# Attention sums: products on v per key chunk, half of the adds on another engine

### What does this kernel compute?

```python
q = (_rmsnorm(cq, q_norm) @ w_uq)...            # 8 heads of 64 + 32 (rotary) rows
for i in range(S // Q_BLOCK):  # causal sweep, keys restricted to the prefix
    s = jnp.einsum('bhqd,bhkd->bhqk', q[:, :, s0:e], k[:, :, :e]) * scale
    p = jax.nn.softmax(jnp.where(mask, s, neg), axis=-1)
    outs.append(jnp.einsum('bhqk,bhkd->bhqd', p, v[:, :, :e]))
```

### What does the change do?

- The product on v (`pvs`) becomes one step for each chunk of keys, two matmuls (one for each head of the pair), in place of one step for each four chunks, eight matmuls.
- P tiles are given back chunk by chunk.
- Of each pair the second head's adds (`padd`) are made by GpSimd; the first head's stay on VectorE. This holds for tiles 1 to 3, as tile 0 has none.
- The diagonal's pieces come in the order (0), (1, 3), (2) in place of (1, 3), (2), (0); the full-width add of piece 0 is still the last one.
- The table of orders, banks and slots is new for all engines, over the whole program. It is left out below.

```diff
@@ -74,7 +74,7 @@
     return PASSES[p][2][s] <= 4 and p != "s0"
 
 
-DIAGONAL = (((1, 128), (3, 384)), ((2, 256),), ((0, 0),))
+DIAGONAL = (((0, 0),), ((1, 128), (3, 384)), ((2, 256),))
 DIAG_AT = {}
 for _g, _pieces in enumerate(DIAGONAL):
     _col = 0
@@ -578,21 +578,22 @@
@@ -578,21 +578,22 @@
 
             heads, keys = (2 * p, 2 * p + 1), 4 * t
             bank(("pvs", t, p, 0), ("oput", t, p))
-            for g in range(t):
-                for kc in range(4 * g, 4 * g + 4):
-                    for hh in heads:
-                        bank(("score", t, hh, kc), ("exp", t, hh, kc))
-                        pe("score", t, hh, kc)
-                        hold("mb", "P", t, hh, kc)
-                        act("exp", t, hh, kc)
-                        if kc == 1:
-                            hold("ma", "part", t, hh)
-                        if kc:
-                            dve("padd", t, hh, kc)
-                pe("pvs", t, p, g)
-                for kc in range(4 * g, 4 * g + 4):
-                    for hh in heads:
-                        drop(("P", t, hh, kc), ("pvs", t, p, g), ("padd", t, hh, max(kc, 1)))
+            for kc in range(keys):
+                for hh in heads:
+                    bank(("score", t, hh, kc), ("exp", t, hh, kc))
+                    pe("score", t, hh, kc)
+                    hold("mb", "P", t, hh, kc)
+                    act("exp", t, hh, kc)
+                    if kc == 1:
+                        hold("ma", "part", t, hh)
+                    if kc:
+                        (pool if hh % 2 else dve)("padd", t, hh, kc)
+                pe("pvs", t, p, kc)
+                for hh in heads:
+                    if kc == 1:
+                        drop(("P", t, hh, 0), ("pvs", t, p, 0), ("padd", t, hh, 1))
+                    if kc:
+                        drop(("P", t, hh, kc), ("pvs", t, p, kc), ("padd", t, hh, kc))
             for g, pieces in enumerate(DIAGONAL):
                 for hh in heads:
                     bank(("score", t, hh, keys + pieces[0][0]), ("dexp4", t, hh, g))
@@ -602,27 +603,32 @@
                     act("dexp4", t, hh, g)
                     for d, _ in pieces:
                         dve("mask", t, hh, d)
+                for d, _ in pieces:
+                    pe("pvs", t, p, keys + d)
+                if g and t:
+                    for hh in heads:
+                        for d, _ in pieces:
+                            (pool if hh % 2 else dve)("padd", t, hh, keys + d)
+                        drop(("Pd", t, hh, g), *[(w, t, x, keys + d) for d, _ in pieces for w, x in (("pvs", p), ("padd", hh))])
             for hh in heads:
                 drop(("q", t, hh), *[("score", t, hh, kc) for kc in range(keys + 4)])
             if p < 3:
                 for hh in heads:
                     query(hh + 2)
             if t:
-                for d in (1, 3, 2, 0):
-                    for hh in heads:
-                        if d == 0:
-                            hold("mb", "den", t, hh)
-                        dve("padd", t, hh, keys + d)
                 for hh in heads:
+                    hold("mb", "den", t, hh)
+                    (pool if hh % 2 else dve)("padd", t, hh, keys)
                     drop(("part", t, hh), ("padd", t, hh, keys))
-            pe("pvs", t, p, t)
             bank(("pden", t, p), ("oln", t, p))
             pe("pden", t, p)
             for hh in heads:
-                for g, pieces in enumerate(DIAGONAL):
-                    drop(("Pd", t, hh, g), ("pvs", t, p, t), *[("padd", t, hh, keys + d) if t else ("pden", t, p) for d, _ in pieces])
                 if t:
+                    drop(("Pd", t, hh, 0), ("pvs", t, p, keys), ("padd", t, hh, keys))
                     drop(("den", t, hh), ("pden", t, p))
+                else:
+                    for g, pieces in enumerate(DIAGONAL):
+                        drop(("Pd", t, hh, g), ("pden", t, p), *[("pvs", t, p, d) for d, _ in pieces])
             hold("ma", "rd", t, p)
             act("oln", t, p)
             act("orec", t, p)
...
@@ -1220,12 +1225,12 @@
         n = self.count[signal] = self.count.get(signal, 0) + 1
         if step in self.turn:
             n = self.turn[step]
-        self.value[step] = (signal, n * (16 if e in ("sync", "pool") else 1))
+        self.value[step] = (signal, n * (16 if e in ("sync", "pool") and step[0] != "padd" else 1))
 
     def semaphore_of(self, e, step):
         if step in self.place:
             return f"slot{self.place[step]}_by_{e}"
-        if e in ("sync", "pool"):
+        if e in ("sync", "pool") and step[0] != "padd":
             return self.transfer(step)
         return f"{e}_{PART[step[0]]}" if step[0] not in NORM_STEPS else f"{e}_norm_{norm_part(step[1])}"
 
@@ -1733,23 +1738,19 @@
             g, col, q0 = DIAG_AT[d]
             return tile("Pd", t, hh, g)[:, col:col + TT - q0], q0
 
-        def pvs(t, p, g):
-
-            if g == 0:
+        def pvs(t, p, kc):
+
+            if kc == 0:
                 bank(("pvs", t, p, 0))
             out = psum(("pvs", t, p, 0))
-            pe.wait_ge(*done(*[("vput", g, i) for i in range(4)]))
-            for i in range(4):
-                for o in range(2):
-                    hh, kc = 2 * p + o, 4 * g + i
-                    pe.wait_ge(*done(("exp", t, hh, kc) if g < t else ("mask", t, hh, i)))
-            for i in range(4):
-                for o in range(2):
-                    hh, kc = 2 * p + o, 4 * g + i
-                    P, q0 = (tile("P", t, hh, kc), 0) if g < t else diagonal_piece(t, hh, i)
-                    ins = nc.tensor.matmul(out[64 * o:64 * o + 64, q0:TT], lhsT=va[:, kc, hh, :], rhs=P, start=kc == 0,
-                                           stop=kc == 4 * t + 3)
-            ins.then_inc(sem(("pvs", t, p, g)))
+            pe.wait_ge(*done(("vput", kc // 4, kc % 4)))
+            pe.wait_ge(*done(*[("exp", t, hh, kc) if kc < 4 * t else ("mask", t, hh, kc - 4 * t) for hh in (2 * p, 2 * p + 1)]))
+            for o in range(2):
+                hh = 2 * p + o
+                P, q0 = (tile("P", t, hh, kc), 0) if kc < 4 * t else diagonal_piece(t, hh, kc - 4 * t)
+                ins = nc.tensor.matmul(out[64 * o:64 * o + 64, q0:TT], lhsT=va[:, kc, hh, :], rhs=P, start=kc == 0,
+                                       stop=kc == 4 * t + 2)
+            ins.then_inc(sem(("pvs", t, p, kc)))
 
         def pden(t, p):
             out, heads = bank(("pden", t, p)), (2 * p, 2 * p + 1)
@@ -1858,6 +1859,30 @@
 
         return {"lowput": lowput, "ga0": ga0, "ga1": ga1, "ga3": ga3, "memkput": memkput, "memvput": memvput, "ktput": ktput,
                 "gvput": gvput, "xqput": xqput, "kput": kput, "vput": vput, "qput": qput}
+
+
+    def sums(e, add):
+        def padd(t, hh, kc):
+
+            acc, d = tile("part", t, hh), kc - 4 * t
+            if kc == 1:
+                e.wait_ge(*done(*left("part", t, hh)))
+                e.wait_ge(*done(("exp", t, hh, 0), ("exp", t, hh, 1)))
+                add(acc, tile("P", t, hh, 0), tile("P", t, hh, 1), ("padd", t, hh, kc))
+                return
+            e.wait_ge(*done(("padd", t, hh, {0: 4 * t + 2, 1: 4 * t - 1, 2: 4 * t + 3, 3: 4 * t + 1}.get(d, kc - 1))))
+            if d < 0:
+                e.wait_ge(*done(("exp", t, hh, kc)))
+                add(acc, acc, tile("P", t, hh, kc), ("padd", t, hh, kc))
+                return
+            g, col, q0 = DIAG_AT[d]
+            e.wait_ge(*done(("mask", t, hh, d)))
+            if d == 0:
+                e.wait_ge(*done(*left("den", t, hh)))
+            add(acc[:, q0:TT] if d else tile("den", t, hh), acc[:, q0:TT], tile("Pd", t, hh, g)[:, col:col + TT - q0],
+                ("padd", t, hh, kc))
+
+        return padd
 
 
     def scalar_program():
@@ -2337,29 +2362,9 @@
             dve.wait_ge(*done(("qput", t, hh)))
             tt(tile("q", t, hh)[64:128, :], psum(("uq", t, hh))[64:128, :], cs_at[t], ALU.mult, ("qrope", t, hh))
 
-        def padd(t, hh, kc):
-
-            acc, d = tile("part", t, hh), kc - 4 * t
-            if kc == 1:
-                dve.wait_ge(*done(*left("part", t, hh)))
-                dve.wait_ge(*done(("exp", t, hh, 0), ("exp", t, hh, 1)))
-                tt(acc, tile("P", t, hh, 0), tile("P", t, hh, 1), ALU.add, ("padd", t, hh, kc))
-                return
-            dve.wait_ge(*done(("padd", t, hh, {0: 4 * t + 2, 1: 4 * t - 1, 2: 4 * t + 3, 3: 4 * t + 1}.get(d, kc - 1))))
-            if d < 0:
-                dve.wait_ge(*done(("exp", t, hh, kc)))
-                tt(acc, acc, tile("P", t, hh, kc), ALU.add, ("padd", t, hh, kc))
-                return
-            g, col, q0 = DIAG_AT[d]
-            dve.wait_ge(*done(("mask", t, hh, d)))
-            if d == 0:
-                dve.wait_ge(*done(*left("den", t, hh)))
-            tt(acc[:, q0:TT] if d else tile("den", t, hh), acc[:, q0:TT], tile("Pd", t, hh, g)[:, col:col + TT - q0], ALU.add,
```

(146 more changed lines are left out.)

30 lines of the change are left out of this document (removed), and 442 rows, old and new, of the table PLAN.

### What did one profiled run look like?

One profiled execution on the slowest core, in us unless ns is written; L12 is line 12 of the kernel. 1 busy time (PEld: TensorE's weight loads), 2 busy tenths in 40 slices (PEclk: granted clock), 3 DMA queues, 4 the chain that ended last, 5 costly groups with the idle time before them and its releaser, 6 DMA issues.

```text
span 1614.9 us, 34453 instructions; the slowest of 8 cores (1604.8 to 1614.9 us)
## 1 busy us (share of the span) xinstructions
PE 1575.9 (98%) x12166; PEld 904.9 (56%) x12166; DVE 996.8 (62%) x1746; ACT 700.2 (43%) x1150; POOL 121.0 (7%) x227
## 2 busy tenths in 40 slices
PE   6999899999999999999999999999999999999997
PEld 2444444444566666666665666666666666444444
DVE  4646624447656467895458886479978745533447
ACT  5202110036765246783257774247676523310114
POOL 0101111110000000000000000000000001001000
PEclk9999999999999999999999999999999999999999
DMA  8788999998667557587797788698433445522212
GB/s 208 101 121 120 125 131 135 123 165 217 149 130 170 151 149 163 102 175 226 221 240 183 174 196 228 188 265 246 125 117 120 129 156 175 166 80 92 79 53 105
DMA packets 80759, 250.34 MB, mean 155 GB/s; under 512 B 9488, under 2 KB 13840, under 8 KB 80144
## 3 DMA queue, kind: packets, MB, share of 16 engines
q0 software_dynamic: 28720, 107.43, 38.4%
q1 hardware_dynamic: 51872, 140.70, 27.8%
HBM read 283.16 MB, written 54.26 MB: 209 GB/s over the span
## 4 chain that ended last, share of the span: by engine, by line
PE 92%; DMA 4%; DVE 2%; issue 1%; ACT 0%; POOL 0%; DVEq 0%; SPq 0%; ACTq 0%; POOLq 0%
PE ps_all L1492 56%; PE ps_all L1494 34%; DMA ring<-f1g 2%; PE ps_all L1750 2%; DMA ma<-memt 1%; DMA ring<-f2bg 1%; DVE mb L2006 1%; DMA hS<-x 0%; DVE hS L2009 0%; ACT mb L1868 0%; DVE B L2009 0%; DVE ma L2006 0%; PE ps_all L1760 0%; DVE ma L2260 0%; PE ps_all L1622 0%
## 5 line engine op out<-in xcount | busy, mean ns | idle before, releaser
L1492 PE MATMUL ps_all<-ntm,ring 128*64 128x512 bf16 x4096 | 485.0, 379 | 1.1 <-DMA ring<-f2bg 0.7
L1492 PEld LDWEIGHTS ps_all<-ntm,ring 128*64 128x64 bf16 x4096 | 283.5, 110 | 155.2 <-issue 3.6
L1494 PE MATMUL ps_all<-B,ring 128*128 128x512 bf16 x1664 | 363.9, 379 | 1.7 <-DVE B L2009 1.1
L1868 ACT ACTIVATE fa<-ps_all 128x512 f32<-128x512 f32 x170 | 101.5, 598 | 405.9 <-PE ps_all L1494 379.2
L1494 PEld LDWEIGHTS ps_all<-B,ring 128*128 128x128 bf16 x1664 | 162.5, 98 | 198.2 <-issue 3.6
L2006 DVE TENSOR_TENSOR aF<-fa,ps_all 128x512 bf16<-128x512 f32 x151 | 103.4, 685 | 188.8 <-PE ps_all L1494 173.4
L2009 DVE SCALAR_TENSOR_TENSOR hS<-ps_all,hS 128x512 f32<-128x512 f32 (+1 forms) x256 | 170.3, 672 | 78.2 <-PE ps_all L1494 53.1
L1868 ACT ACTIVATE mb<-ps_all 128x512 bf16<-128x512 f32 (+2 forms) x334 | 177.8, 577 | 79.3 <-PE ps_all L1492 73.4
L1868 ACT ACTIVATE ma<-ps_all,hv 128x512 f32<-128x512 f32 (+1 forms) x143 | 97.1, 682 | 198.4 <-PE ps_all L1492 194.6
L1494 PE MATMUL ps_all<-aF,ring 128*128 128x512 bf16 (+1 forms) x736 | 164.2, 371 | 5.0 <-DMA ring<-f1d 5.0
L2009 DVE SCALAR_TENSOR_TENSOR ma<-ma,ps_all 128x512 f32<-128x512 f32 x96 | 66.0, 687 | 128.4 <-PE ps_all L1492 121.7
(11 more groups left out here) (160 smaller groups left out, 1442.8 us busy)
## 6 DMA issues: line engine op xcount, KB each, us to landing
ring<-wb SPq DMA_DIRECT2D x112, 512.0 KB, 4.6
ring<-f1g POOLq DMA_DIRECT2D x44, 512.0 KB, 9.8
ring<-f2bg POOLq DMA_DIRECT2D x44, 512.0 KB, 4.0
wb<-wm POOLq DMA_DIRECT2D x28, 512.0 KB, 13.9
ma<-spill SPq DMA_DIRECT2D x48, 256.0 KB, 5.5
ring<-wb SPq DMA_DIRECT2D x48, 256.0 KB, 3.9
ring<-f2g POOLq DMA_DIRECT2D x22, 512.0 KB, 8.4
f2bg<-ring SPq DMA_DIRECT2D x22, 512.0 KB, 6.7
```

Source lines behind the costliest of these rows:

```text
L1492: ins = nc.tensor.matmul(out[o:o + 64], lhsT=w[:, o:o + 64], rhs=x, start=start, stop=stop)
L1494: return nc.tensor.matmul(out, lhsT=w, rhs=x, start=start, stop=stop)
L1868: nc.scalar.activation(out=out, in_=in_, func=func, scale=scale, **kw).then_inc(sem(step))
```

### How fast was the old version?

| what | value |
|---|---|
| time, median of 3 runs | 1614.38 us (1613.23 to 1616.82) |
| profiled execution, its own time | 1615.99 us |
| span of its slowest core (core 6) | 1614.9 us |
| spans of the eight cores | 1604.8 to 1614.9 us |
| mean granted TensorE clock | 0.996 to 0.999 |
| TensorE busy | 1575.9 us (98%) |
| VectorE busy | 996.8 us (62%) |
| ScalarE busy | 700.2 us (43%) |
| GpSimd busy | 121.0 us (7%), 227 instructions |

### What did the forecast say?

TensorE was taken to bound the kernel where the change acts. A gain of 4 to 5 us of its 8.5 us idle, less 1 to 2 us for new waits, gave 1611 us, range 1603 to 1627 us.

### Did it help?

The kernel now needs 0.95% more time.

The kernel after takes 1628.92 us (median of 5 runs, 1627.48 to 1637.69), the kernel before 1615.05 us (median of 5 runs). The ratio is 1.0095, with a 95% interval of 1.0062 to 1.0128: slower by about 1%, or 14 us. One run of the kernel before was disturbed (1857.99 us) and is left out of the ratio. The profiled execution is the longest of the five: 1637.69 us, with a span of 1636.6 us on core 6, and 1623.5 to 1636.6 us over the cores.

What follows compares the result with a forecast made beforehand.

Steps and rivals of the forecast that it cites:

- 132 adds leave VectorE, 79 us: On VectorE: 96 adds 512 wide (66 us) and 36 narrower (perhaps 13 us) leave, nearly all beside TensorE and worth nothing themselves.
- The finer products and earlier freed tiles take 4 to 5 us of TensorE's idle time: Attention of the last three query tiles: products waiting for fewer inputs and P tiles freed singly gain 4 to 5 us.
- TensorE bounds the stage, so little can be won: Attention of the last three query tiles, 530 us: TensorE idle only 8.5 us, about the most the new order can remove.
- The 1 to 2 us set aside for new waits: Taken off the 4 to 5 us gain for waits that come new with the change.
- GpSimd's add takes between 0.69 and 1.37 us, and a chain fits: Last tile: a pair's 15 adds take 10 to 21 us on GpSimd, four pairs 41 to 82 of 110 us.
- The strongest way to slower: late sums stall TensorE 1 us per pair, 1626 us: GpSimd adds of 1.4 us or more delay denominators and ring loads over 12 pairs; slower by over 0.2% had chance 0.33.

### Why was the prediction wrong?

The forecast was 1611 us (1603 to 1627), a gain of 3 to 4 us; the kernel took 1628.92 us, 14 us more than before.

The main cause: the adds on GpSimd block VectorE, so VectorE is not relieved, and the new order of TensorE's products needs that relief. When an add of GpSimd is under way, a full-width VectorE add with both operands in SBUF ends about 0.55 us after the end of GpSimd's add, whenever within it the VectorE add began. VectorE's full adds went from 685 to 1053 ns and its busy time from 996.8 only to 988.8 us, though 132 adds had left it. With GpSimd's adds cut to 32 columns and all else as in the kernel after, VectorE was busy for 937.5 us and the kernel took 1614.81 us, all of the loss gone. With those short adds followed by full-width adds that nobody reads, it took 1633.04 us. With such unread adds put beside the old kernel, it went to 1682.43 us. And with the new order but every add on VectorE, where nothing blocks and nothing is relieved, it took 1633.22 us.

Point by point:

- "132 adds leave VectorE, 79 us": this is the step that failed. The count was right, and so was the sum: in the new order, the lengths of VectorE's instructions add up to 80 us more with all adds on VectorE than with GpSimd's adds cut short. But where instructions follow each other closely their records overlap, so busy time differs by only 66 us, and eight copies had come to VectorE, 6.5 us. That leaves a relief of 59 us (996.8 to 937.5 us), and blocking gave 51 us of it back (988.8 us). The prediction had no term for what GpSimd's adds do to VectorE. Nothing in the profile of the old kernel showed it, for GpSimd did no arithmetic there.
- "The finer products and earlier freed tiles take 4 to 5 us of TensorE's idle time": wrong. In the attention stretches that idle time rose from 8.5 to 21.6 us. In the diff's list of steps, the products on the diagonal now follow directly on its masks, where the old program had queries and all of the diagonal's adds ahead of them; how the table places them was not compared. The products' waits for VectorE's tiles rose from 1.0 to 7.5 us. With the new order and all adds on VectorE, the kernel took 1633.22 us while VectorE was as busy as before (1003.3 us); with the same order and VectorE at 937.5 us it took 1614.81 us, and this wait was 2.5 us. So the order does depend on a relief that never came. Which part of the new order is to blame, the place of the masks or the new banks and slots, was not tried alone.
- "TensorE bounds the stage, so little can be won": right. With the relief in full and the new order the kernel took 1614.81 us, within 0.2% of before (ratio 0.998 to 1.0). The 1 to 2 us set aside for new waits were far too small: TensorE's idle time rose by 13 us.
- "GpSimd's add takes between 0.69 and 1.37 us, and a chain fits": right, with 1.21 to 1.22 us for full width in the mean, and 1.16 us where VectorE was not in the way. In the last attention stretch, 120 us, GpSimd was busy for 55.8 us. The Trainium skill, page "GPSIMD Engine Reference", section "Elementwise — side-by-side cycle accounting", gives 1.96 times VectorE's time at 2048 elements; here it is 1219 over 685 ns, 1.78 times at 512, contention included.
- "The strongest way to slower: late sums stall TensorE 1 us per pair, 1626 us": near in time, but by another way. Products with ones waited for GpSimd for 2.2 us in all. Of the ring loads that GpSimd issues, TensorE waited on the slowest core in the attention of the last three tiles for one, for 0.6 us.

The two parts of the change do not add up. The moved adds alone, in the old order, cost 12 us (1627.47 us); the new order alone, with all adds on VectorE, 18 us (1633.22 us); both together 14 us. In all three, products on v wait for tiles of VectorE longer than the 1.0 us of the kernel before: 2.6 us with the moved adds alone (and 2.6 us more for GpSimd's sums), 7.9 us with the new order alone, 7.5 us with both.

### What carries over to other kernels?

Before elementwise work goes from VectorE to GpSimd, list what VectorE runs beside it. If those are instructions with two operands in SBUF, price each meeting with the wait for GpSimd's whole add, not only the moved work with its new length; here, work that read one operand from PSUM kept its length. A quick test is to put unread adds of the planned length on GpSimd beside the kernel as it is: if that alone costs time, blocking is there. The test shows more than the move will cost (here 65 us against 12 to 14 us), since VectorE keeps all of its own work in it. And an order that was built around the relief of an engine should be tried with that engine's load unchanged, to see how much it leans on it.
